# Two PSUM banks or three for the scatters, gathers and transposes of an expert stage

**Trace summary.** One profiled execution on the slowest core, in us unless ns is written; L12 is line 12 of the kernel. 1 busy time (PEld: TensorE's weight loads), 2 busy tenths in 40 slices (PEclk: granted clock), 3 DMA queues, 4 the chain that ended last, 5 costly groups with the idle time before them and its releaser, 6 DMA issues.

```text
span 2293.4 us, 30803 instructions
## 1 busy us (share of the span) xinstructions
PE 2222.7 (97%) x11459; PEld 1683.1 (73%) x11459; DVE 1314.9 (57%) x1757; ACT 896.7 (39%) x1199; POOL 25.8 (1%) x32
## 2 busy tenths in 40 slices
PE   9999898899999999999999999989999999999997
PEld 8886777644444443687888878878888888888886
DVE  7796465422222222656656756657777777774443
ACT  5563354311111111544445544445343443443332
POOL 1000000000000000000000000000000000000000
PEclk9999999899999999999999999999999999999999
DMA  7765355499999999657555455545665665666663
GB/s 255 216 179 147 113 188 201 173 383 408 398 412 409 404 410 408 208 184 235 178 168 171 156 159 184 165 145 177 187 189 188 187 191 185 191 208 193 195 193 120
DMA packets 301293, 519.38 MB, mean 226 GB/s; under 512 B 24032, under 2 KB 196096, under 8 KB 292224
## 3 DMA queue, kind: packets, MB, share of 16 engines
q1 hardware_dynamic: 298272, 505.51, 64.3%
q0 software_dynamic: 2912, 12.38, 1.6%
HBM read 515.67 MB, written 5.27 MB: 227 GB/s over the span
## 4 chain that ended last, share of the span: by engine, by line
PE 89%; DVE 6%; ACT 2%; issue 1%; DMA 1%; POOL 0%; DVEq 0%; SPq 0%; ACTq 0%; POOLq 0%
PE acc L659 29%; PE acc L680 24%; PE acc L683 12%; PE ps L1079 9%; PE acc L1101 5%; PE tp L1029 3%; DVE wlo L1812 2%; PE tp L1041 2%; PE tp L1042 1%; PE tp L760 1%; PE ps L828 1%; ACT whi L1361 1%; DMA mw<-in_w_expert_up 1%; PE tp L843 0%; DVE h L2354 0%
## 5 line engine op out<-in xcount | busy, mean ns | idle before, releaser
L1812 DVE TENSOR_TENSOR wlo<-raw,whi 128x1024 fp32r<-128x1024 f32 x572 | 675.5, 1221 | 226.8 <-ACT whi L1361 222.7
L680 PE MATMUL acc<-xhl,whi 128*128 128x512 f32 x2496 | 792.9, 399 | 6.0 <-issue 3.9
L1361 ACT ACTIVATE whi<-raw 128x1024 fp32r<-128x1024 f32 x572 | 582.1, 1054 | 369.8 <-DMA raw<-in_w_down 135.5
L683 PEld LDWEIGHTS acc<-xhl,wlo 128*128 128x128 f32 x2496 | 470.4, 188 | 111.2
L683 PE MATMUL acc<-xhl,wlo 128*128 128x256 f32 x2496 | 492.1, 279 | 0.0
L680 PEld LDWEIGHTS acc<-xhl,whi 128*128 128x128 f32 x2496 | 382.6, 189 | 10.7 <-issue 7.3
L1079 PE MATMUL ps<-mw,xg 128*64 128x512 f32 x1024 | 229.8, 595 | 2.0 <-DMA mw<-in_w_expert_up 1.3
L2354 DVE TENSOR_TENSOR h<-tp,h 128x512 f32<-128x512 f32 x120 | 82.4, 690 | 171.6 <-PE tp L1042 171.5
L1079 PEld LDWEIGHTS ps<-mw,xg 128*64 128x64 f32 x1024 | 70.8, 137 | 140.9 <-issue 137.6
L659 PE MATMUL acc<-whi,xhl 128*128 128x512 f32 x480 | 157.2, 397 | 0.0
L659 PE MATMUL acc<-whi,ah 128*128 128x512 f32 x336 | 130.7, 389 | 0.0
(11 more groups left out here) (391 smaller groups left out, 2357.0 us busy)
## 6 DMA issues: line engine op xcount, KB each, us to landing
raw<-in_w_in SPq DMA_DIRECT2D x352, 256.0 KB, 3.0
raw<-in_w_up SPq DMA_DIRECT2D x352, 256.0 KB, 2.9
mw<-in_w_expert_gate SPq DMA_DIRECT2D x128, 512.0 KB, 8.2
mw<-in_w_expert_up SPq DMA_DIRECT2D x128, 512.0 KB, 9.2
mw<-in_w_expert_down SPq DMA_DIRECT2D x64, 1024.0 KB, 11.9
raw<-in_w_down SPq DMA_DIRECT2D x176, 256.0 KB, 3.5
raw<-in_w_out SPq DMA_DIRECT2D x128, 256.0 KB, 3.3
raw<-in_w_ple_gate SPq DMA_DIRECT2D x64, 256.0 KB, 3.5
```

The costliest lines, as they stand in the source:

```text
L680: pe.matmul(out(ct).rearrange("p (m n) -> p m n", m=2), wh[:, ct * P:ct * P + P], ahl[:, :, k, :], start=first, stop=False, skip_group_che ...
L683: mm = pe.matmul(out(ct)[:, S:2 * S], wl[:, ct * P:ct * P + P], ahl[:, 0, k, :], start=False, stop=last, skip_group_check=True)
L1361: act.activation(whi[:, m % RING, :], raw[:, m % RING, :], ACT.Copy).then_inc(hi_ready, 1)
L1812: dve.tensor_tensor(wlo[:, m % RING, :], raw[:, m % RING, :], whi[:, m % RING, :], ALU.subtract).then_inc(lo_ready, 1)
```

**Old kernel.**

| | before |
|---|---|
| median time | 2294.76 us |
| the profiled execution, time | 2295.18 us |
| its span | 2293.4 us |
| TensorE busy | 2222.7 us (97%) |
| VectorE busy | 1314.9 us (57%) |
| ScalarE busy | 896.7 us (39%) |
| gate and up matmuls (L1079) | 1024, first at 439.8 us, last group at 918.1 us |
| additions of scatters (L2354) | 120 of 0.690 us |
| expert weights per load | gate 512 KB x128, up 512 KB x128, down 1024 KB x64 |
| mean rate of HBM reads and writes over the span | 227 GB/s |

**Reference program.**

```
comb = jnp.sum(jax.nn.one_hot(ids, N_EXPERTS, dtype=jnp.float32) * weights[..., None], axis=1)
out = jnp.zeros((b * s, d), jnp.float32)
for e in range(N_EXPERTS):
    hid = jax.nn.silu(t @ w_gate[e]) * (t @ w_up[e])
    out = out + (hid @ w_down[e]).astype(jnp.float32) * comb[:, e:e + 1]
```

**Patch.** Gate and up of every pair go to `ps[0]`. `ps[1]` becomes the third bank in the turn of gathers, scatters and transposes, and each use waits for the read of the use three before it. The first gate and up step of a pair waits for `hid` of the pair before it, and no longer for that of the pair two before.

```diff
-        t_read = [sem(f"t_read{b}") for b in range(2)]
+        t_read = [sem(f"t_read{b}") for b in range(3)]
...
+        slots_tp = [tp[0], tp[1], ps[1]]
+
+        def read_times(b, uses):
+
+            return (uses + 2 - b) // 3
+
         def after_steps(dve_or_act):
-            for b in range(2):
-                dve_or_act.wait_ge(t_read[b], (USES + 1 - b) // 2)
+            for b in range(3):
+                dve_or_act.wait_ge(t_read[b], read_times(b, USES))
...
             def use():
 
-                b = tu.n % 2
-                if tu.n >= 2:
-                    pe.wait_ge(t_read[b], tu.n // 2)
+                b = tu.n % 3
+                if tu.n >= 3:
+                    pe.wait_ge(t_read[b], tu.n // 3)
                 tu.n += 1
-                return tp[b]
+                return slots_tp[b]
...
                 if c == 0:
-                    for b in range(2):
-                        pe.wait_ge(t_read[b], (gathered[g // 2] + 1 - b) // 2)
-                    if g >= 2:
-                        pe.wait_ge(hid_ready, g - 1)
+                    for b in range(3):
+                        pe.wait_ge(t_read[b], read_times(b, gathered[g // 2]))
+                    if g:
+                        pe.wait_ge(hid_ready, g)
...
-                        mm = pe.matmul(ps[g % 2][r, :].rearrange("p (a n) -> p a n", a=2), x_e,
+                        mm = pe.matmul(ps[0][r, :].rearrange("p (a n) -> p a n", a=2), x_e,
...
-                act.activation(sg[:, g % 2, :], ps[g % 2][:, 0:256], ACT.Silu).then_inc(silu_ready, 1)
+                act.activation(sg[:, g % 2, :], ps[0][:, 0:256], ACT.Silu).then_inc(silu_ready, 1)
...
-                dve.tensor_tensor(hid[:, g % 2, :], sg[:, g % 2, :], ps[g % 2][:, 256:512], ALU.mult).then_inc(hid_ready, 1)
+                dve.tensor_tensor(hid[:, g % 2, :], sg[:, g % 2, :], ps[0][:, 256:512], ALU.mult).then_inc(hid_ready, 1)
```

More of the change, by code:

```diff
@@ L1608, in gathered @@
                 act.wait_ge(t_done, tu.n + 1)
-                b = tu.n % 2
-                act.activation(xg[:, q % 2, 2 * k:2 * k + 2, :].rearrange("p a b -> p (a b)"), tp[b][:, :],
+                b = tu.n % 3
+                act.activation(xg[:, q % 2, 2 * k:2 * k + 2, :].rearrange("p a b -> p (a b)"), slots_tp[b][:, :],
                                ACT.Copy).then_inc(t_read[b], 1)
@@ L1622, in transposed @@
             def transposed(g):
-                b = tu.n % 2
+                b = tu.n % 3
                 act.wait_ge(t_done, tu.n + 1)
-                act.activation(hid_t[:, :, :].rearrange("p a b -> p (a b)"), tp[b][:, 0:S], ACT.Copy).then_inc(hid_lo, 1)
-                act.activation(GT[:, g % 2, :], tp[b][:, S:2 * S], ACT.Copy).then_inc(t_read[b], 1)
+                act.activation(hid_t[:, :, :].rearrange("p a b -> p (a b)"), slots_tp[b][:, 0:S], ACT.Copy).then_inc(hid_lo, 1)
+                act.activation(GT[:, g % 2, :], slots_tp[b][:, S:2 * S], ACT.Copy).then_inc(t_read[b], 1)
                 tu.n += 1
@@ L2349, in scattered @@
             def scattered(k):
-                b = tu.n % 2
+                b = tu.n % 3
                 dve.wait_ge(t_done, tu.n + 1)
                 hh = h[:, k % 2, k // 2 * 512:k // 2 * 512 + 512]
-                dve.tensor_tensor(hh, tp[b][:, :], hh, ALU.add).then_inc(t_read[b], 1)
+                dve.tensor_tensor(hh, slots_tp[b][:, :], hh, ALU.add).then_inc(t_read[b], 1)
                 tu.n += 1
             def slot_weights():
-                b = tu.n % 2
+                b = tu.n % 3
                 dve.wait_ge(t_done, tu.n + 1)
-                o = tp[b][:, 0:2 * PAIRS].rearrange("p (g q) -> p g q", q=2)
+                o = slots_tp[b][:, 0:2 * PAIRS].rearrange("p (g q) -> p g q", q=2)
                 for q in range(2):
```

**Outcome.** Change in run time: -0.2%.

The changed kernel took 2288.56 us (median of 18 runs, 2283.98 to 2294.02), the kernel before 2294.45 us in the same sessions (18 runs, 2290.22 to 2300.62). That is 5.9 us less; the ratio is 0.998 with a 95% interval of 0.9972 to 0.9988. A later session gave 2289.31 against 2295.14 us, 0.9972 (0.9961 to 0.9984). The profiled execution after has a span of 2289.9 us against 2293.4, which is 3.5 us and not 5.9: the mean clock granted to TensorE was 0.991 in the one and 0.989 in the other, and it differs outside the expert stage (from 1300 to 1500 us 1.00 and 0.99), so what follows compares the expert stages, where it is 1.00 from 480 us on in both.

What follows compares the result with a forecast made beforehand. TensorE was taken to bound the expert stage, loads close behind. Of 0.65 to 0.75 us removed a pair, capped at about 0.78, 0.5 us was taken over 13 pairs: 6.5 us, giving 2288.3 us, range 2284.5 to 2294.0.

Steps and rivals of the forecast that it cites:

- TensorE sets the pace before the change, the loads close behind: Expert stage: TensorE busy 39.70 of 40 us at full clock, loads close behind; the chain of waits repeats every 31.03 us.
- Waits removed a pair: 0.65 to 0.75 us: Expert stage: waits for a bank around transposes and at second scatters fall away, together 0.65 to 0.75 us a pair.
- The largest wait: Behind the transposes: the next scatter waits for an addition; with a third bank it needs an older gather's, 0.3 us.
- The wait ahead of the transposes: In front of the transposes, which wait for a gather's read: 0.15 us gained.
- The second scatters of the four moves: Four weight loads, each held back until after the addition before it ends: perhaps 0.05 to 0.08 us gained each.
- The shared gate-and-up bank costs nothing: Gate and up: the added wait for the previous pair's multiplication is one the transposes have already waited for, so nothing.
- The loads cap the gain at 0.78 us a pair, from the 416 GB/s of one window: Expert weight loads: 12.58 MB a pair at 416 GB/s takes 30.25 us against 31.03, so at most about 0.78 us.
- 0.5 us over 13 pairs, 6.5 us, and nothing from the last pairs: Expert stage: 0.5 us over 13 pairs, 6.5 us; the last pairs, already near the loads' rate, add nothing.
- The feared way to a slower kernel: Gate and up stall on late weights, additions and yl evictions delay down: 0.5 us a pair, 2303 us; over 0.3% slower: 0.06.

**Why the prediction was nearly right.**

The prediction was 2288.3 us, in a range of 2284.5 to 2294.0; measured were 2288.56 us, 5.9 us less than before.

The main cause of the outcome: the third bank takes 1.25 us a pair out of TensorE's waits, and the DMA loads of the expert weights, which then run without a pause at 412 to 415 GB/s, let through only part of it. With half of each down weight left out of these loads (from the second pair on, in both kernels), the same change brought 18.7 us (2294.35 to 2275.65) instead of 5.9.

- **TensorE sets the pace before the change, the loads close behind.** Right. With these lighter loads the kernel before took 2294.35 us, beside 2294.51 with the full ones, and a pair of experts stayed at 31.03 us.
- **Waits removed a pair: 0.65 to 0.75 us.** Too small, and this term missed most: it was 1.25 us (pairs of 29.78 us with lighter loads). The largest wait was seen behind the transposes and priced at 0.3 us, on the ground that the scatter there would need only the bank of an older gather; the gain was 0.14, with 0.04 more at the gather that follows. The older gather turned out to be the one of the move just ahead of the transposes: ScalarE read it until 608.61 us and the scatter's weights loaded at 608.72. Where the read was done in time, with the third bank given to the transposes alone, the gain at this place was 0.29. The wait ahead of the transposes was priced at 0.15 us and was 0.42: before, their weights loaded 0.77 us after those of the scatter, after it 0.35. The second scatters of the four moves (scatter, gather, scatter) were priced at 0.05 to 0.08 us each and were 0.17, 0.17, 0.26 and 0.10. A price was taken from the gap between a release and TensorE's next weight load (0.12 us), but this load could have been placed well ahead of the release, during the gather's own matmuls. The 0.26 is that of the move in which VectorE first multiplies `hid` (0.42 us) and so adds later.
- **The shared gate-and-up bank costs nothing.** Right as far as the runs show: with lighter loads, pairs ran at 29.78 us, with TensorE busy for 40.00 of 40 us, and the gain of 1.25 us is what the weight loads of the scatters, gathers and transposes moved closer together (1.28).
- **The loads cap the gain at 0.78 us a pair, from the 416 GB/s of one window.** The mechanism was right, the size was off by two. The highest rate of a 40 us window was taken as one that lasts; over eight pairs after the change the loads kept 30.62 us a pair, which leaves 0.41 us under 31.03. The Trainium skill (DMA: Bandwidth & Descriptors, Where 436 GB/s comes from) puts the ceiling of the 16 DMA ports at 435.2 GB/s. The loads of the changed kernel stay at 412 to 415, some 5% below that, with the engines' busy share at 1.02.
- **0.5 us over 13 pairs, 6.5 us, and nothing from the last pairs.** That the sum came out is in part luck, because two errors met: more freed on TensorE, less let through. With the loads letting only 0.41 us through, it hardly counted that the waits were priced at half their size. In the profiles it is 9.1 us over the first thirteen pairs and 3.2 us given back in the last two, which had no gathers and had lived on weights that lay ready. That the last pairs add nothing was the part that missed: they take back.
- **The feared way to a slower kernel: bursts of late weights, and down multiplications held up by additions and evictions, at 0.5 us a pair.** The waits for weights did come (TensorE's weight loads for gate and up waited 22.3 us for them, 3.0 in the kernel before), but they ate only what had been gained. No down multiplication is shown waiting for an eviction; two waited for their weights, 1.3 us in all.

A third bank for the transposes alone, with all else on two banks, frees 0.70 us a pair (30.33 us a pair with lighter loads). With full loads it was 2.2 and 4.9 us faster than the kernel before in two sessions (2292.36 against 2294.51, 2290.23 against 2295.14), where the whole change was 5.9 and 5.8 us faster. Over twelve pairs of the profiles it gained 6.0 and 6.6 us, the whole change 7.5 and 8.5. There, a bit over half of the waits was worth nearly 0.8 of what all of them were; the times by themselves do not exclude that it is worth only its share, 0.70 of 1.25.

**What to carry to other kernels.**

When one engine is 97% busy and another resource stands close behind, price a change on both: what it frees on the first and the floor of the second, and add up the second over the whole stage, last iterations included. Take the floor from what a stretch keeps up, not from its best window. A wait that comes from having only two buffers can be larger than the idle time on the matmul rows (here 1.25 us a pair against 0.3): compare the starts of TensorE's weight loads with those of an unhindered sequence, since the next load could have gone ahead of the release. And with three buffers ask again who read the third one last: the wait that is removed can uncover the next.

**What the runs showed of the hardware.**

The DMA loads of the changed kernel kept 412 to 415 GB/s for 400 us on one core, with pieces of 512 KB and 1 MB, and their time to land rose only from 9.2 to 11.0 us (median) from the kernel in which the rate dipped (down to 258 GB/s in a microsecond between 600 and 640 us) to the one in which it did not (389 at the least). In the kernel before they were at 405 GB/s on average and yet cost TensorE next to nothing: taking 17% of their bytes away left its time at 2294.35 us, beside 2294.51. A busy share of 1.01 to 1.03 on the DMA engines was there in both the kernel that waited for loads and the one that didn't, so that share alone didn't tell them apart; the rate did, by varying between 400 and 415 in the one and hardly at all in the other.
